# Gate/up weight refills of the third and fourth expert group requested in one piece instead of two halves

## What was changed

One constant goes from 10 to 4. It is used in `up_pieces`, and through it in `up_mark` (what TensorE waits for) and in SyncE's loop over the groups.

```diff
--- before.py
+++ after.py
@@ -30,7 +30,7 @@
 DN = (FF // P) * D
 SLOT = GU + DN
 RING = 6
-HALVED = 10
+HALVED = 4
 FIXED, FIXED_AT = 6, 20
```

## What the kernel has to compute

```python
D_MODEL, SEQ, DEPTH = 1024, 256, 2
N_EXPERTS, TOP_K, EXPERT_FF = 32, 4, 256

for l in range(DEPTH):
    h = _rms_norm(x, norm1_g[l])
    proj = h @ w_in[l]
    ...                      # pooling, RG-LRU and dilated attention mixers
    x = x + mix @ w_out[l]
    x = x + _moe(_rms_norm(x, norm2_g[l]), ...)

def _moe(h, router_w, router_b, w_gate_up, b_gate_up, w_down, b_down):
    logits = t @ router_w + router_b
    top_val, top_idx = lax.top_k(logits, TOP_K)
    gates = jax.nn.softmax(top_val, axis=-1)
    ...
    gu = xb @ w_gate_up[e] + b_gate_up[e]             # 1024 -> 512, per expert
    gate = jnp.minimum(gu[..., :EXPERT_FF], 7.0)
    up = jnp.clip(gu[..., EXPERT_FF:], -7.0, 7.0)
    act = (up + 1.0) * gate * jax.nn.sigmoid(1.702 * gate)
    y = act @ w_down[e] + b_down[e]                   # 256 -> 1024
    ...                                               # gate-weighted sum over the four experts
```

## Baseline

| | us |
|---|---|
| time, median of 3 runs (lowest, highest) | 682.49 (681.1, 683.44) |
| the profiled execution: its own time | 682.82 |
| the profiled execution: span of the trace | 681.0 |
| TensorE (PE) busy | 649.0 (95%) |
| VectorE (DVE) busy | 306.7 (45%) |
| ScalarE (ACT) busy | 164.5 (24%) |
| DMA, hardware queue q1: share of 16 engines' span | 83.8% |
| mean DMA rate over the span | 345 GB/s |
| mean granted TensorE clock | 0.995 |

### Its profile

How to read it: one execution, slowest core, us unless ns; L and a number is a source line. 1 busy time by engine, 2 the same in 40 slices (tenths; PEclk the granted TensorE clock), 3 DMA queues, 4 the chain that set the end, 5 groups by cost and what they waited for, 6 DMA issues and landing times.

```text
span 681.0 us, 9688 instructions
## 1 busy us (share of the span) xinstructions
PE 649.0 (95%) x3506; PEld 331.3 (49%) x3506; DVE 306.7 (45%) x797; ACT 164.5 (24%) x403; POOL 74.7 (11%) x102
## 2 busy tenths in 40 slices
PE   6999999999999999999699999999999999999984
PEld 3478454635445444444255855555544444444422
DVE  1357773744453332223152976556454233332313
ACT  2013452312221111113121054241211122221111
POOL 1045423000000000000010662220000000000000
PEclk9999999999999999999999999999999999999997
DMA  8991196289999999999999507933999999999994
GB/s 330 430 423 79 69 426 258 78 325 394 403 425 423 426 424 425 430 418 421 406 422 431 221 1 294 383 140 141 419 388 394 429 425 421 428 422 423 421 414 167
DMA packets 30082, 234.95 MB, mean 345 GB/s; under 512 B 3344, under 2 KB 3984, under 8 KB 8912
## 3 DMA queue, kind: packets, MB, share of 16 engines
q1 hardware_dynamic: 30032, 234.29, 83.8%
HBM read 233.23 MB, written 1.05 MB: 344 GB/s over the span
## 4 chain that ended last, share of the span: by engine, by line
PE 75%; DMA 14%; SPq 4%; DVE 4%; issue 2%; POOL 0%; DVEq 0%; ACT 0%; POOLq 0%
PE bank L820 22%; DMA ring<-experts 12%; PE bank L849 9%; PE bank L679 7%; PE bank L578 7%; PE bank L786 7%; PE bank L592 6%; PE bank L876 4%; PE bank L606 4%; SPq L432 2%; DMA ring<-w_in 2%; PE bank L834 1%; PE bank L858 1%; PE bank L807 1%; PE bank L527 1%
## 5 line engine op out<-in xcount | busy, mean ns | idle before, releaser
L820 PE MATMUL bank<-ring,tokens 128*64 128x512 f32 (+1 forms) x768 | 142.4, 595 | 0.0
L1469 DVE TENSOR_SCALAR slot_home<-bank 128x256 fp32r<-128x256 f32 x26 | 11.0, 424 | 157.0 <-PE bank L836 157.0
L820 PE MATMUL bank<-gate_up_slot,tokens 128*64 128x512 f32 (+1 forms) x160 | 71.0, 595 | 3.6 <-DMA ring<-experts 3.6
L820 PEld LDWEIGHTS bank<-ring,tokens 128*64 128x64 f32 (+1 forms) x768 | 41.2, 123 | 67.3 <-issue 67.2
L820 PE MATMUL bank<-slot,tokens 128*64 128x512 f32 (+1 forms) x160 | 71.1, 595 | 0.0
L849 PE MATMUL bank<-ring,act_turned 128*64 128x512 f32 (+1 forms) x352 | 65.7, 597 | 0.9 <-ACT act_turned L1756 0.9
L786 PE MATMUL bank<-selection,token_parts 128*128 128x256 f32 x448 | 65.9, 292 | 0.0
L786 PEld LDWEIGHTS bank<-selection,token_parts 128*128 128x128 f32 x448 | 56.6, 190 | 18.2 <-issue 18.0
L1756 ACT COPY act_turned<-bank 128x256 f32<-128x256 f32 x26 | 9.7, 372 | 226.0 <-PE bank L836 226.0
L679 PE MATMUL bank<-area,hT 128*128 128x512 f32 x128 | 59.7, 604 | 1.0 <-DVE x L1233 1.0
L578 PE MATMUL bank<-ring,hT 128*128 128x512 f32 x128 | 56.8, 600 | 1.6 <-DMA ring<-w_in 1.4
(11 more groups left out here) (276 smaller groups left out, 867.9 us busy)
## 6 DMA issues: line engine op xcount, KB each, us to landing
ring<-experts SPq DMA_DIRECT2D x80, 1024.0 KB, 15.5
ring<-experts SPq DMA_DIRECT2D x24, 2048.0 KB, 21.2
ring<-w_in SPq DMA_DIRECT2D x15, 1152.0 KB, 19.3
slot<-experts SPq DMA_DIRECT2D x16, 1024.0 KB, 17.8
gate_up_slot<-experts SPq DMA_DIRECT2D x6, 2048.0 KB, 19.7
slot<-experts SPq DMA_DIRECT2D x6, 2048.0 KB, 20.9
area<-w_out SPq DMA_DIRECT2D x2, 4096.0 KB, 32.0
hT<-experts SPq DMA_DIRECT2D x8, 1024.0 KB, 20.4
```

Of the source, the lines that this page charges most:

```text
L820: mm = pe.matmul(bank[0][c:c + w, :], xT[:, p.par, k, p.off + c:p.off + c + w], up_w[slot_of(j)][:, k * 2 * FF:(k + 1) * 2 * FF], start=False,
L1469: dve.tensor_scalar(home[:, :], bank[2][:, 0:SEQ], 0.0, None, ALU.is_gt).then_inc(home_ok.sem, 1)
```

## Expected

The prediction saw TensorE, busy 95%, in a close race with the expert weight stream, which has the last word. Two layers of 3.4 us sum to 6.8 us, to 689.3 us; it predicted 689.2 us, range 686.0 to 691.5.

## On the chip

New time over old: 1.0062, so slower.

| | before | after |
|---|---|---|
| time, median of nine executions (lowest, highest), us | 682.49 (680.06, 684.5) | 686.58 (685.23, 689.24) |
| the profiled execution's own time / span, us | 682.82 / 681.0 | 687.52 / 685.7 |
| mean granted TensorE clock | 0.995 | 0.988 |
| DMA packets | 30082 | 28353 |

The ratio is 1.0062, with a 95% interval of 1.0042 to 1.0081: the change makes the kernel 4.2 us slower (2.9 to 5.5). The two profiled executions lie 4.7 us apart.

What follows compares the result with a forecast made beforehand.

Steps and rivals of the forecast that it cites:

- The size of the hole: Behind group 2 in each layer: without the early request the gap in the weight stream grows by 3.4 us.
- The second group of the change: Behind group 3: request moves back about as much, but backlog ahead has already moved 3.4 us; the dip adds little.
- Where it arrives: TensorE's mid-stage slack hides the delay at first; it arrives at the groups of four places, where TensorE already waits.
- How much arrives: At the groups of four places the delay adds to TensorE's waits in full: 2 x 3.4 = 6.8 us.
- the stream has the last word: Near the end of layer 0 TensorE waits for expert weights, before a gate/up product and inside the last one.
- The rival: TensorE's mid-stage slack or small holes in the later stream absorb 3.4 us a layer; 682.5 us; within 0.3%: 0.06.

Runs made afterwards that it cites:

- the hole made 9.5 us long: Kernel of the change with the whole requests behind group 2 also waiting for the down products of group 1; 694.34 us, ratio 1.016 to before.

## Afterwards

### Why the time came out as it did

**Main cause.** The kernel got 4.2 us slower (2.9 to 5.5) because, in each of its two layers, the request that used to go out halfway through the gate/up products of group 2 now goes out at their end, 3.4 us later, at a moment when the weight queue is empty. The DMA engines move next to nothing for most of that time: the loss behind group 2 (what the stream falls short of 423 GB/s there, in us) grows from 1.2 to 4.3 us in layer 0, with the rate at 33, 0 and 0 GB/s from 165 to 168 us where it was 188 and 287 from 165 to 167. The whole stream of weights behind it comes that much later, and TensorE waits for it 115 us further on: 6.5 us before the products of group 10 in the two layers, instead of 1.7. With the requests cut in two halves as before, but sent at the late moment, the kernel took 686.59 us, as with the change (686.58). So it is the moment and not the size of the requests, the packets or the order of landing.

**The size of the hole: right to within 0.4 us.** The prediction read the growth of the hole as the distance between two request times, 167.83 - 164.41 us and 499.41 - 496.00 us, 3.4 us each. Measured were 3.0 us in each layer. That subtraction is only valid because the queue was running dry when the first half was asked for; with work still queued, as behind group 3 in the change, a later request adds almost nothing. Between a request and its first bytes lies a latency. With the change the request is issued from 167.24 to 167.58 us, the stretch from 168.0 to 168.2 us still moves nothing, and bytes flow in that from 168.2 to 168.4 us. The Trainium skill, page "DMA: Bandwidth & Descriptors", section "Latency and other measured facts", puts the first byte of a DMA from a queue like SyncE's at about 600 ns. The trace agrees, if the time is counted from the end of the request: some 0.6 us, and 1.0 us from its start. This latency is in the hole before and after, so it drops out of the difference.

**The second group of the change: right.** The prediction said that the late requests behind group 3 add little, since the backlog ahead of them has moved by the same 3.4 us. The hole there went from 0.7 to 1.0 us in layer 0 and from 1.2 to 0.8 us in layer 1. The runs that took the parts apart confirm it: with only the two places behind group 2 whole, the kernel lost 2.9 us; with only the four behind group 3 whole, 3.2 us, with a hole of 3.6 us there; with both, 4.2 us instead of 6.1.

**Where it arrives: right in the place.** From the start of group 0 to that of group 9 TensorE takes 133.55 us in both kernels, so the slack of the middle hides the hole for over 110 us. It comes out at group 10, the second group of four places, where TensorE waits for landings: 6.5 us in the two layers instead of 1.7.

**How much arrives: the step that was mis-sized.** The prediction let 3.4 us a layer pass in full into the time, 6.8 us in all; 4.2 us arrived. Its direction and range held, the sum was too large by 1.6 times, and the two layers did not behave alike: in the profiled executions the expert stage of layer 0 got 4.05 us longer and that of layer 1 only 1.63 us. Of these 5.7 us, 1.0 us is lost again outside the two stages, where the change does nothing, and 0.5 us lies between the profiled executions and the medians. So part of the distance to 6.8 us is no effect of the change but the difference from one execution to the next. Inside the stages the term was made up otherwise than the prediction had it:

- The stream slipped by less: the loss behind group 2 grew by 3.0 us a layer and not by 3.4, and that behind group 3 changed by +0.3 and -0.4 us.
- At group 10, where TensorE first waits for it, 3.27 us of it arrive in layer 0 and 1.49 us in layer 1. In the other kernels with one long hole a layer it was 0.7 to 3.0 us. Between the first refill and the start of group 10 the stream had moved 60.0 and 60.2 MB before, 60.0 and 59.7 MB with the change, and 59.6 to 59.9 MB with the requests halved but late or with only one of the two places whole, though the same weights had landed; 0.4 MB are 0.9 us at 425 GB/s. It looks as if some of the DMA engines run ahead less when a hole has let them catch up with each other. That is argued from the sums and was not isolated.
- The clock fell, which the prediction did not have. After waits of 3.7 and 2.8 us before group 10 the granted clock is 0.50, and the products of this group take 8.70 and 8.66 us instead of 7.00, 1.7 us a layer.
- The waits inside the last group shrank. Before, TensorE waited there 2.5 us for landings in layer 0 and 1.9 us in layer 1; with the change 0.0 and 0.3 us. The prediction took these waits as a sign that the stream has the last word and so that a slip is paid in full. But TensorE now reaches that group 4.9 and 3.1 us later, by the slip and by the slower products, and finds more of the weights there. In layer 1 the last group gets 1.50 us shorter, which nearly pays for the low clock. In layer 0 it gets only 0.83 us shorter, as the clock is low a second time in its down products: four steps of them take 3.30 instead of 1.74 us.

With TensorE kept busy by small products during the wait before group 10, the clock stayed at 1.0 there, group 10 to 11 took 15.34 instead of 17.03 us, the waits in the last group came back with 1.8 and 2.3 us, and the two stages together were 0.8 us shorter than with the change. The time was 687.6 us, so no gain showed in it. In that kernel and in the one with the halved but late requests, whose holes are those of the change, the two stages got 4.9 and 4.7 us longer than before, against 5.7.

With the hole made 9.5 us long, the kernel lost 10.9 us (9.0 to 12.8) of a slip of 14.3 us. So a longer hole is not hidden; whether the swallowed part is a fixed amount or a share stays open.

**The rival.** The strongest way to no change at all was slack in TensorE or holes in the later stream that absorb the 3.4 us. From 187 us to the end of layer 0 the slices of before stand at 406 to 430 GB/s (the 403 that the prediction read is the slice with the dip at 181 us in it). The later stream ran at the same rate in both kernels, 425 and 426 GB/s from 190 to 280 us, and closed nothing; the slack in the middle delayed the cost and did not remove it.

### What to carry to other kernels

Where a stream of loads feeds a stage to its end, look for the moments at which its rate dips: there the queue is dry, and a request that goes out later moves the whole stream by nearly that much (3.0 of 3.4 us here), even if no engine waits within the next 100 us. Several late requests in a row cost about one of them, the first that meets the empty queue, so test them apart before adding them up. For the sum, do not pass a slip on in full because the last stage waits for loads: check what else will make the engine late there, as a wait and a slower product can share one and the same slack.

### What the runs showed of the hardware

The granted TensorE clock halved after rather short waits, and not by the length of the wait alone. It fell to 0.50 after waits of 2.5, 2.6, 2.8, 2.9 and 3.7 us before group 10 in three kernels, and of 5.7 and 5.9 us in that with the longest hole, and stayed at 1.0 after waits of 1.8 and 2.0 us in the kernel with only places 10 and 11 whole, as after those of 0.4 and 1.3 us before the change. But ahead of the last group's down products of layer 0, where TensorE waits 2.2 us for VectorE in every kernel, the clock fell with the change and stayed at 1.0 before it. Twenty bf16 products of 256 columns, 2.36 us in all, kept it at 1.0 with 1.17 us of waiting behind them. The Trainium skill, page "TensorE: Matmul & The Clock Gate", section "Part 1: The HAM clock gate", has the clock fall from 2.4 to 1.2 GHz when the array has been idle and come back when it has been busy; by that, the trace agrees. Here the low clock before group 10 cost 1.7 us of product time a layer. Most of that was not paid, as the next wait for loads was shorter: without the low clock the two stages together took 0.8 us less, in one profile of each kernel.
